# Key search in half-slab portions, listed attention places, and four DOWN slabs put behind the other group's output projection, in a two-layer decoder kernel

## The chip, the cores and the metric

The kernel runs as one program on one NeuronCore of a Trainium2 chip. The metric is the device time of one execution in microseconds (us); lower is better. Everything below is float32 data; matrix products are made from a high and a rest part of each operand.

## The reference, cut to what matters

Two decoder layers over a prompt of 1024 tokens and 8 sample groups of 4 tokens, width 1024. The change touches the second (odd) layer only:

```python
h = x @ w_in                                     # odd mixer: C (pooling) and D (sparse attention)
pooled = multiscale_pool(ext, pos)               # trailing windows 2, 4, 8, 16
c_out = einsum('ntgc,gcd->ntgd', pooled, c_w) * c_scale
# D, per query: indexer scores, the best 256 keys (prompt; 129 for a sample), softmax over those alone
score = einsum('nth,nths->nts', wi, relu(einsum('nthd,nsd->nths', qi, ki_all)))
_, idx = lax.top_k(where(admissible, score, -inf), k_sel)
att = softmax(q . k[idx] * ATT_SCALE) . v[idx]
x = layer_norm(ALPHA * x + concatenate([c_out, att]) @ w_out, ln_mix_g, ln_mix_b)
# conv FFN: up-projection to 2 x 2816, causal width-3 convolution, gated, down-projection
hc = causal_dwconv(concatenate([hist, x @ w_up]), conv_w) + conv_b
x = layer_norm(ALPHA * x + (silu(hc[..., :2816]) * hc[..., 2816:]) @ w_down, ln_ffn_g, ln_ffn_b)
```

## The kernel before, in words

**Slabs.** The weights are cut into slabs of 128 output rows, and the whole run is a list of 398 slab steps (`SLAB_OF`, `GROUP_OF`, `DEPTH_OF`). SyncE loads slab n into RAW, ScalarE writes its high part WH (L1119), GpSimd the rest WL (L1617, two depth rows at a time), and TensorE makes three products for each 128-row depth chunk (`slab_chunk`, L700, L701, L704). Two PSUM banks alternate, so that slab n+2 starts only when VectorE or ScalarE has emptied slab n (`slab_ready`).

**Groups.** Tokens are in two column groups: GA, the first 512 prompt tokens, and GB, the other 512 and the 32 sample tokens (544 columns). The odd layer's FFN over GA (pass 2) starts at step F1A = 238 and has 76 slabs in blocks of nb = 4, 6, 6, 6: each block 2nb UP slabs (convolved by the taps L1909 and L1912, gated into HHA and HLA, L2031) and 8 DOWN slabs of depth nb, whose sums go to Z (L1955). A name "F1A+36" below is that slab. F1A+8 to +15, +28 to +35, +48 to +55 and +68 to +75 are DOWN. After it come O1B, 8 slabs of GB's output projection, and F1B, GB's own FFN (pass 3), 76 slabs.

**What is put beside the slabs.** Every engine's program calls `beside(n, end)` at the middle (end 0) and at the end (end 1) of slab n. During pass 2 this carries, for GB's attention:

- the key search `best` on VectorE: MAX8 (L2260) and MATCH_REPLACE8 (L2258) in turn, 64 steps over the 640 scores of query block 4 and 64 over the 768 of block 5, as many after each slab's end as the table `TOP45` says;
- the search of the sample tokens, `S_ROUNDS` (L2228, L2230), the same for 32 rows of 544 scores;
- the thresholds of blocks 6 and 7: a bisection in which VectorE updates a bound tk (L2302 to L2346) and ScalarE counts the scores above it (signs, L1331), in turn, one step at each place in `STEPS67`;
- 16 attention units; unit r begins at half slab 74 + 4r of the pass (`B_FIRST`, `B_PERIOD`) and goes through logits (TensorE), row maximum (L2382), exponent (ScalarE, PRB, L1385), reciprocal (L2388), turned probabilities, values (L964), and the kept result XL (`att_rest`, L2394, waited for by TensorE before the bank is used again);
- `blocked` (L2209): 64-partition copies that spread the sample queries into block-diagonal arrays, QIs after F1A+1 and QBs after F1A+8.

**The join.** After the 76th slab TensorE makes the C mixer's four products of GB (`c_mixed`, L999, from pooledB), ScalarE and VectorE keep them as XH and XL (`c_kept`, `c_rest` L2401), the 8 slabs of O1B run, then the norm of their result: sums of Z and its squares over the rows (`norm_sums`, L753 to L771), statistics, mean and deviation spread over the partitions (`norm_spread`), and per row centred (GpSimd), scaled (VectorE), given gain and shift as XH (ScalarE, L1218), and the rest XL (VectorE, L2010). Only then can the first slab of F1B multiply. The final norm of GA's FFN result (norm 5) is made during O1B and F1B, behind those slabs.

The order on each engine is the order of its program, written out by hand through these tables; nothing is scheduled at run time. A wait on one engine holds all that stands behind it on that engine.

Of the kernel before, what the change touches and what calls it, by code (L numbers as in the profile page):

```python
# [111 lines left out]
NORM_GROUP = (GA, GB, GA, GB, GA, GA, GB, GB)  # L112
NORM_END = (O0[0] + 7, O0[1] + 7, F0B - 1, O1A - 1, I1B - 1, O1B - 1, F1B - 1, STEPS - 1)
NORM_PARAM = (0, 0, 1, 1, 2, 3, 2, 3)
NORM_FINAL = (5, 7)
NORM_PLAIN = (0, 1, 2, 3, 4, 5)
X_ROWS = {q: KD * (1 + x) for x, q in enumerate((0, 1, 2, 3, 4, 6))}
# [97 lines left out]
def build(nc, io):  # L215
    with ExitStack() as ctx:
# [479 lines left out]
        def _(pe):  # L696
# [77 lines left out]
            def ffn(pz, blocks):  # L774
                gr = pz % 2
                hh, hl = ffn_place(pz)[3:]
                for n, nb, c in blocks:
# [206 lines left out]
            def c_mixed(g, gr):  # L984
# [1643 lines left out]
```

## Time and profile before

| | |
|---|---|
| time, median of 3 runs | 2619.81 us (2618.88 to 2620.03) |
| the profiled execution's own time | 2628.06 us |
| its span in the trace | 2626.3 us |
| TensorE (PE) busy | 2483.4 us, 95% |
| VectorE (DVE) busy | 1426.6 us, 54% |
| GpSimd (POOL) busy | 1384.9 us, 53% |
| ScalarE (ACT) busy | 1169.9 us, 45% |
| mean granted TensorE clock | 0.973 |
| chain that ended last: PE, DVE, ACT | 28%, 10%, 2% of the span |

The span is the time from the first to the last instruction that the profiler recorded. A busy share is a mean over stages with different limits; the stretches of pass 2 and of the join stand apart in the rows below. Busy TensorE time is at the clock that was granted then: the same products take twice as long where the clock is 0.5.

### The profile page before, as it was taken

To read this page: it belongs to the slowest core of one execution; us is meant where nothing else is said; L and a number is where in the kernel's file an instruction comes from. 1 tells how busy PE (TensorE), PEld (TensorE's weight loads), DVE (VectorE), ACT (ScalarE), POOL (GpSimd) and SP (SyncE) were. 2 spreads that over 40 slices of the span, in tenths; PEclk is the share of its full clock that TensorE was granted. 3 is DMA by queue.
4 is the path that set the end of the run, shared out by engine and by line. 5 is a ranking of instruction groups with operands and counts; after the bars stand their busy time and mean duration, and the time that the engine had idled before them with its cause. 6 is when DMAs were issued, how large, how long until landed. Compare 5 with 4: busy or idle time off the path is not lost. (4 is left out here: it accounts for less than half of the span.)

```text
span 2626.3 us, 40568 instructions
## 1 busy us (share of the span) xinstructions
PE 2483.4 (95%) x15758; PEld 2188.5 (83%) x15758; DVE 1426.6 (54%) x2335; ACT 1169.9 (45%) x1956; POOL 1384.9 (53%) x1970
## 2 busy tenths in 40 slices
PE   8999999999998998999999988899799998999997
PEld 8999887888898788989889865666577787999997
DVE  2333566322466577663457547988854455443345
ACT  3211345333443534454544456666586634333233
POOL 3322566455476964454477877333233365555564
PEclk9999989999999999999999999999899998999998
DMA  3111222233223222222134332464112222223222
GB/s 141 41 42 42 90 80 95 89 97 96 92 85 103 84 85 63 83 64 82 63 96 135 105 97 83 125 186 152 49 57 99 81 97 74 89 79 93 87 87 83
DMA packets 100650, 234.44 MB, mean 89 GB/s; under 512 B 15530, under 2 KB 36554, under 8 KB 100074
## 3 DMA queue, kind: packets, MB, share of 16 engines
q1 hardware_dynamic: 88928, 209.90, 25.4%
q10 hardware_dynamic: 11530, 21.94, 2.3%
q8 instruction: 125, 2.05, 0.3%
q14 instruction: 67, 0.55, 0.1%
HBM read 218.35 MB, written 13.45 MB: 88 GB/s over the span
## 5 line engine op out<-in xcount | busy, mean ns | idle before, releaser
L1617 POOL TENSOR_TENSOR WL<-RAW,WH 128x256 fp32r<-128x256 f32 x1432 | 1118.1, 811 | 1196.6 <-ACT WH L1119 1196.2
L700 PE MATMUL PS<-XH,WH 128*128 128x272 f32 (+3 forms) x3288 | 1050.9, 330 | 34.7 <-DVE XL L2010 10.6
L701 PE MATMUL PS<-XL,WH 128*128 128x272 f32 (+3 forms) x3288 | 1033.9, 325 | 0.0
L704 PE MATMUL PS<-XH,WL 128*128 128x272 f32 (+3 forms) x3288 | 864.5, 325 | 0.1
L700 PEld LDWEIGHTS PS<-XH,WH 128*128 128x128 f32 x3288 | 625.3, 190 | 105.9 <-issue 56.0
L1119 ACT ACTIVATE WH<-RAW 128x1024 fp32r<-128x1024 f32 (+2 forms) x398 | 386.5, 971 | 627.2 <-DMA RAW<-in_slabs 601.5
L701 PEld LDWEIGHTS PS<-XL,WH 128*128 128x128 f32 x3288 | 624.9, 190 | 38.6 <-issue 1.0
L704 PEld LDWEIGHTS PS<-XH,WL 128*128 128x128 f32 x3288 | 556.3, 190 | 41.1 <-POOL WL L1617 0.5
L700 PE MATMUL PS<-HH,WH 128*128 128x272 f32 (+1 forms) x880 | 262.8, 313 | 18.4 <-DVE HL L2031 14.6
L701 PE MATMUL PS<-HL,WH 128*128 128x272 f32 (+1 forms) x880 | 260.2, 310 | 0.0
L704 PE MATMUL PS<-HH,WL 128*128 128x272 f32 (+1 forms) x880 | 216.0, 311 | 0.0
L1896 DVE TENSOR_SCALAR cvB<-extB,fpar 128x560 f32<-128x560 f32 x88 | 58.3, 662 | 251.2 <-POOL extB L1729 192.8
L700 PEld LDWEIGHTS PS<-HH,WH 128*128 128x128 f32 x880 | 167.0, 190 | 32.1 <-DVE HL L2031 15.9
L1958 DVE TENSOR_TENSOR Z<-Z,PS 128x512 f32<-128x512 f32 (+1 forms) x96 | 67.6, 704 | 213.3 <-PE PS L704 212.3
L701 PEld LDWEIGHTS PS<-HL,WH 128*128 128x128 f32 x880 | 166.8, 189 | 7.7
L704 PEld LDWEIGHTS PS<-HH,WL 128*128 128x128 f32 x880 | 145.3, 190 | 7.3 <-POOL WL L1617 0.2
L1909 DVE SCALAR_TENSOR_TENSOR cvB<-PS,fpar,cvB 128x510 f32<-128x510 f32 x44 | 32.9, 749 | 151.1 <-ACT carry L1267 151.1
L1273 ACT ACTIVATE extB<-PS 128x272 f32<-128x272 f32 (+2 forms) x264 | 65.8, 323 | 110.0 <-PE PS L704 110.0
L1662 POOL TENSOR_TENSOR Z<-Z,sqb 128x512 f32<-128x512 f32 (+1 forms) x64 | 92.9, 1468 | 13.6 <-ACT sqb L1196 13.6
L1331 ACT ACTIVATE signs<-SC,tk 128x896 int8<-128x896 f32 (+1 forms) x62 | 73.1, 1180 | 55.6 <-DVEq L2363 55.6
L700 PE MATMUL PS<-HHA,WH 128*128 128x512 f32 x176 | 75.3, 428 | 16.5 <-DVE Z L1955 9.2
L1909 DVE SCALAR_TENSOR_TENSOR cvA<-PS,fpar,cvA 128x510 f32<-128x510 f32 x44 | 32.9, 748 | 103.5 <-ACT carry L1267 95.1
(336 smaller groups left out, 3198.4 us busy)
## 6 DMA issues: line engine op xcount, KB each, us to landing
RAW<-in_slabs SPq DMA_DIRECT2D x268, 512.0 KB, 3.5
RAW<-in_slabs SPq DMA_DIRECT2D x96, 384.0 KB, 3.1
RAW<-in_slabs SPq DMA_DIRECT2D x36, 256.0 KB, 2.7
KP<-in_ck SPq DMA_DIRECT2D x16, 256.0 KB, 3.3
VP<-in_ck SPq DMA_DIRECT2D x16, 256.0 KB, 3.3
KP<-in_cv SPq DMA_DIRECT2D x16, 256.0 KB, 3.0
VP<-in_cv SPq DMA_DIRECT2D x16, 256.0 KB, 3.3
xb_rows<-spill ACTq DMA_DIRECT2D x8, 272.0 KB, 4.5
```

The lines of the kernel that those rows point to most:

```text
L700: pe.matmul(o, WH[n % 3][:, k, :], hi(k)[:, c], start=first, stop=False)
L701: pe.matmul(o, WH[n % 3][:, k, :], lo(k)[:, c], start=False, stop=False)
L704: mm = pe.matmul(o, WL[n % 3][:, k, :], hi(k)[:, c], start=False, stop=last)
L1119: act.activation(WH[n % 3][:, 0:kc, :], RAW[n % 3][:, 0:kc, :], ACT.Copy).then_inc(w_hi, 1)
L1273: ins = act.activation(dst, src_, ACT.Copy)
L1331: ins = act.activation(out, SC[b], ACT.Sign, scale=tk[:, SG, x:x + 1], bias=tk[:, CAND, x:x + 1], accum_out=total)
L1617: pool.tensor_tensor(WL[n % 3][:, rows, :], RAW[n % 3][:, rows, :], WH[n % 3][:, rows, :].bitcast(F32), ALU.subtract).then_inc(w_lo, 1)
L1662: pool.tensor_tensor(z, z, LNS[q][3][:, :], ALU.subtract).then_inc(ln_sub, 1)
L1896: dve.tensor_scalar(out, row[:, 2:2 + w], taps_w[2], taps_w[3], ALU.mult, ALU.add).then_inc(tap_sem, 1)
L1909: dve.scalar_tensor_tensor(out[:, 2:HALF], bank[:, 0:HALF - 2], taps_w[0], out[:, 2:HALF], ALU.mult, ALU.add).then_inc(tap, 1)
L1958: dve.tensor_tensor(by_bank(z, gr), by_bank(z, gr), slot(n), ALU.add).then_inc(evac_done[n % 2], 1)
```

## The change

**The join.** The last four DOWN slabs of pass 2 (depth 6, F1A+72 to +75) are taken out of their place and run after the 8 slabs of O1B. So O1B begins at step 310 and F1B stays at 322. The norm of O1B's result (now norm 5) has its sums after O1B+8, its spread after O1B+9, and its rows during the four DOWN slabs, in the order 4, 5, 6, 7, 0, 1, 2, 3; its first four rows are centred by VectorE and not GpSimd. The C rows of GB (0 to 3) lie in buffers of their own (CHB, CLB), because the place in XH and XL where they stood is still pass 2's hidden data HHA; the norm's output rows 0 to 3 therefore wait for the last DOWN slab (`mm_done`, F1B). GA's final norm (now 6) is summed at F1B+2 to +9. The four `c_mixed` products stand after O1B-2 and O1B-1, two each, and wait no longer for the last attention unit; the loads of pooledB and of the FFN history are issued earlier.

**The key search.** Its steps are split between the two halves of each slab (`halves`), and its tables are new: block 4 also at I1B+15 to +17, before the pass; no step at F1A+8 to +19 but the second half of +7; 3 a slab at +20 to +27; 4 a slab at +28 to +35; 3 at +36 to +45 and 2 at +46.

**Attention and samples.** The begins of the 16 units are listed (`B_BEGINS`): five half slabs apart at first, then six, then 3 or 4 in turn. The sample rounds have another table and what follows them stands one slab later. `blocked` moves from VectorE to GpSimd as multiplications by a mask of halves over all 128 partitions, 8 at F1A+3 and 8 at F1A+12.

```diff
-O1B = F1A + FFN_SLABS
-F1B = O1B + KD
+LATE_ROWS = 4
+O1B = F1A + FFN_SLABS - LATE_ROWS
+F1B = O1B + KD + LATE_ROWS
...
-S_DOTS, S_FIRST = 4, 20
-S_ROUNDS = dict(zip(range(F1A + S_DOTS + 3, F1A + S_FIRST - 1), [2] + [1] * 8 + [2] * 3))
-B_FIRST, B_PERIOD = 74, 4
+S_DOTS, S_FIRST = 4, 21
+S_ROUNDS = dict(zip(range(F1A + S_DOTS + 3, F1A + S_FIRST - 1), (2, 1, 0, 1, 1, 0, 1, 0, 1, 2, 2, 2, 3)))
+B_BEGINS = (74, 79, 84, 89, 95, 98, 102, 106, 109, 113, 116, 120, 123, 127, 130, 134)
...
-TOP45 = dict(zip(list(range(F1A + 2, F1A + 7)) + list(range(F1A + 10, F1A + 42)),
-                 [3, 3, 2, 2, 2] + [1] * 6 + [2] * 3 + [4] * 9 + [5] * 8 + [4, 5, 5, 5, 5, 4]))
+def halves(first, counts):
+    return {(first + x, end): (c + 1 - end) // 2 for x, c in enumerate(counts) for end in range(2)}
+TOP4 = {**halves(I1B + 15, [5, 5, 3]), **halves(F1A + 2, [5, 5, 5, 5, 4, 4]), **halves(F1A + 20, [3] * 7 + [2])}
+TOP5 = {**halves(F1A + 28, [4] * 8), **halves(F1A + 36, [3] * 10 + [2])}
...
+                        if n + s == O1B:
+                            out1_b()
+                        slab(down_at(n, s), hh, hl)
...
-                    pe.wait_ge(ao_lo, 36)
                     if g >= 2:
                         pe.wait_ge(cevac, 4 + g - 1)
...
+                for g in {(O1B - 2, 1): (0, 1), (O1B - 1, 1): (2, 3)}.get((n, end), ()):
+                    c_mixed(g, GB)
...
             ffn(2, ffn_blocks(2))
-            for g in range(4):
-                c_mixed(g, GB)
-            for m in range(KD):
-                slab(O1B + m, rows_of(XH, GB), rows_of(XL, GB), order=[4, 5, 6, 7, 0, 1, 2, 3], ...)
-            norm_sums(6)
-            norm_spread(6)
             ffn(3, ffn_blocks(3))
...
+                if q == EARLY and m == 0:
+                    act.wait_ge(mm_done, F1B)
...
+            def blocked(dst, src, done):
+                for h in range(HEADS):
+                    pool.tensor_scalar(dst(h), src[:, h // 2, HALF:WID[GB]].rearrange("p (s q) -> p s q", s=SEQS),
+                                       own_half[:, h % 2:h % 2 + 1], None, ALU.mult).then_inc(done, 1)
...
+                if (n, end) == (F1A + S_DOTS - 1, 0):
+                    pool.wait_ge(roped, 28)
+                    blocked(lambda h: QIs[:, :, DEC * h:DEC * h + DEC], QIB_, qib_set)
+                if (n, end) == (F1A + S_DOTS + 8, 0):
+                    pool.wait_ge(qb_zero, 4)
...
+                scaled, rest = {(F1B - 2, 0): ((0, 1), (0, 1)), (F1B - 2, 1): ((2, 3), (2,)), (F1B - 1, 0): ((4,), (3,)),
+                                (F1B - 1, 1): ((5, 6, 7), (4, 5, 6, 7))}.get((n, end), ((), ()))
...
+                for top in (TOP4, TOP5):
+                    for u in range(top.get((n, end), 0)):
+                        best(taken[0])
```

**What moves on VectorE at the first DOWN slabs of pass 2.** Before, from the last gated rows of the first block (HLA) to the first two DOWN sums; ssc are the sample scores, QB and QBs the sample queries, hfA the gated rows, Z the sum:

```order
L2230 MATCH_REPLACE ssc<-s_189,ssc 32x544
L2031 TENSOR_TENSOR HLA_157<-hfA,HHA_166 128x512
L2209 COPY QBs_213<-QB__133 64x8x4 x2
L2209 COPY QBs_214<-QB__133 64x8x4 x2
L2209 COPY QBs_215<-QB__133 64x8x4 x2
L2209 COPY QBs_216<-QB__133 64x8x4 x2
L1951 TENSOR_TENSOR Z<-XH,XL 128x512
L1955 SCALAR_TENSOR_TENSOR Z<-Z,PS 128x512
L2228 MAX s_189<-ssc 32x8
L2230 MATCH_REPLACE ssc<-s_189,ssc 32x544
```

The same place after the change (L2308 and L2310 are the sample search, L2338 and L2340 the key search, L2113 makes HLA, L2027 the sum):

```order
L2310 MATCH_REPLACE ssc<-s_190,ssc 32x544
L2338 MATCH_REPLACE SC_151<-m8a,SC_151 128x640
L2340 MAX m8a<-SC_151 128x8
L2113 TENSOR_TENSOR HLA_158<-hfA,HHA_167 128x512
L2023 TENSOR_TENSOR Z<-XH,XL 128x512
L2027 SCALAR_TENSOR_TENSOR Z<-Z,PS 128x512
L2308 MAX s_190<-ssc 32x8
L2310 MATCH_REPLACE ssc<-s_190,ssc 32x544
```

The eight copies are gone from between HLA and the first sum, and two key search steps now stand ahead of HLA.

**What moves on VectorE at F1A+40 and +41.** Before, from HLA to the kept attention result; SC_150 are the key scores, L2313 to L2321 the threshold update that ScalarE's signs wait for, L2394 is `att_rest`:

```order
L2031 TENSOR_TENSOR HLA_155<-hfA,HHA_164 128x512
L2388 RECIPROCAL prc<-psm 128x1 x2
L2258 MATCH_REPLACE SC_150<-m8a,SC_150 128x768
L2260 MAX m8a<-SC_150 128x8
L2258 MATCH_REPLACE SC_150<-m8a,SC_150 128x768
L2260 MAX m8a<-SC_150 128x8
L2258 MATCH_REPLACE SC_150<-m8a,SC_150 128x768
L2313 TENSOR_SCALAR tk<-tk 128x2
L2315 SCALAR_TENSOR_TENSOR tk<-tk 128x2
L2317 TENSOR_TENSOR tk<-tk 128x2
L2321 TENSOR_SCALAR signs_209,tk<-SC_151,tk 128x896 x2
L2321 TENSOR_SCALAR signs_212,tk<-SC_151,tk 128x1024 x2
```

The same place after the change (L2393 to L2401 are the threshold update, L2474 is `att_rest`, L2468 the reciprocal):

```order
L2113 TENSOR_TENSOR HLA_156<-hfA,HHA_165 128x512
L2340 MAX m8a<-SC_151 128x8
L2393 TENSOR_SCALAR tk<-tk 128x2
L2395 SCALAR_TENSOR_TENSOR tk<-tk 128x2
L2397 TENSOR_TENSOR tk<-tk 128x2
L2401 TENSOR_SCALAR signs_210,tk<-SC_152,tk 128x896 x2
L2401 TENSOR_SCALAR signs_213,tk<-SC_152,tk 128x1024 x2
L2474 TENSOR_TENSOR XL<-PS,XH 128x128
L2468 RECIPROCAL prc<-psm 128x1 x2
L2338 MATCH_REPLACE SC_151<-m8a,SC_151 128x768
L2340 MAX m8a<-SC_151 128x8
```

One search step and not five stands ahead of the threshold update, and the kept attention result comes before the reciprocal and the next steps.

**What moves on TensorE between O1B and F1B.** Before, from O1B's last products (XH, WH_59) through the norm's sums (zs and zq are the row sums, sqa the squares, onesd the ones) to F1B's first slab:

```order
L701 MATMUL PS<-XL,WH_59 128x272
L704 MATMUL PS<-XH,WL_56 128x272 x2
L753 MATMUL PS<-zs_247,onesd 128x272 x2
L756 MATMUL PS<-onesd,zs_247 68x1 x8
L761 MATMUL PS<-onesd,zq_248 68x1 x8
L771 MATMUL PS<-sqa_249,onesd 128x272 x2
L700 MATMUL PS<-XH,WH_60 128x272
L701 MATMUL PS<-XL,WH_60 128x272
```

After the change the same sums (L793 to L801) follow one of the four DOWN slabs, and the spread (L811) the next one's end:

```order
L744 MATMUL PS<-HHA_169,WL_56 128x512
L793 MATMUL PS<-zs_246,onesd 128x272 x2
L796 MATMUL PS<-onesd,zs_246 68x1 x8
L801 MATMUL PS<-onesd,zq_247 68x1 x8
L740 MATMUL PS<-HHA_164,WH_60 128x512
L741 MATMUL PS<-HLA_155,WH_60 128x512
...
L744 MATMUL PS<-HHA_169,WL_57 128x512
L811 MATMUL PS<-sqa_248,onesd 128x272 x2
L740 MATMUL PS<-HHA_164,WH_61 128x512
```

A whole DOWN slab of 18 products stands between the sums and the spread, and two more slabs between the spread and F1B.

## Rows read from the trace of the kernel before

**Rows 1.** Stretches: length, busy PE, PEld, DVE, ACT, POOL, granted clock, DMA, GB/s.

```profile
1617.77:1706.11 88.34, 68.00 (x268) 50.38 (x271) 80.15 (x154) 49.68 (x80) 38.24 (x45) 0.90 0.41 128
1748.28:1803.74 55.46, 51.02 (x459) 36.99 (x463) 50.46 (x96) 31.81 (x58) 17.97 (x25) 0.94 0.65 199
1803.74:1916.00 112.26, 88.51 (x454) 66.40 (x456) 91.44 (x189) 73.61 (x148) 31.32 (x44) 0.88 0.16 51
1916.00:2119.63 203.63, 202.85 (x1213) 154.87 (x1214) 94.97 (x182) 133.58 (x239) 74.65 (x100) 1.00 0.26 84
2119.63:2142.86 23.23, 20.27 (x131) 18.30 (x131) 8.98 (x15) 8.20 (x12) 10.83 (x13) 0.93 0.19 62
2179.88:2208.30 28.42, 16.19 (x90) 13.53 (x91) 18.02 (x26) 14.56 (x20) 13.09 (x13) 0.70 0.07 19
```

**Rows 2.** TensorE's waits, 1617.77 to 1916: total us, count, longest.

```profile
PE PS L964 <- DVE XL L2394: 13.9, 2, 12.0
PE PS L700 <- DVE Z L1955: 12.2, 5, 4.4
PE PS L700 <- DVE HLA L2031: 4.4, 2, 2.4
PE PS L964 <- ACT PRB L1385: 3.5, 1, 3.5
```

**Rows 3.** VectorE in time order at F1A+8: start, length, instruction.

```profile
1625.58 0.69 DVE L2031 TENSOR_TENSOR HLA<-hfA,HHA 128x512 fp32r<-128x512 f32 x1
1626.19 6.88 DVE L2209 COPY QBs<-QB__133 64x32 f32<-64x32 f32 x8
```

**Rows 4.** VectorE's search, 1617.77 to 1916: busy us, mean ns, idle before.

```profile
L2260 DVE MAX8 m8a<-SC 128x8 f32<-128x768 f32 (+1 forms) x58 | 52.1, 898 | 1.4
L2258 DVE MATCH_REPLACE8 SC<-m8a,SC 128x768 f32<-128x768 f32 (+1 forms) x58 | 51.2, 883 | 0.0
```

**Rows 5.** VectorE in time order while TensorE is in F1A+38 and F1A+42.

```profile
1819.45 0.16 DVE L2302 TENSOR_TENSOR tk<-tk 128x2 uint32<-128x2 f32 x1 [2.58 <-ACT signs L1331]
1867.82 0.41 DVE L2313 TENSOR_SCALAR tk<-tk 128x2 f32<-128x2 f32 x1
1873.79 0.29 DVE L2394 TENSOR_TENSOR XL<-PS,XH 128x128 fp32r<-128x128 f32 x1
```

**Rows 6.** The copies of L2209 at F1A+8: least, median, most ns; first and last start.

```profile
L2209 DVE COPY QBs<-QB__133 x8: 178/422/2353, 1626.2 to 1632.9; 64x32 f32<-64x32 f32 x8
```

**Rows 7.** GpSimd's small copies: busy us, mean ns.

```profile
L1781 POOL COPY peB<-phist 128x120 f32<-128x120 f32 x4 | 1.2, 291 | 0.0
L1788 POOL COPY pst<-peB 128x15 f32<-128x15 f32 x4 | 3.5, 888 | 2.9 <-ACT peB L1529 2.6
```

**Rows 8.** TensorE's waits, 2119 to 2210.

```profile
PE PS L700 <- DVE XL L2010: 5.7, 6, 3.3
PE PS L771 <- DVE sqa L1993: 4.3, 1, 4.3
PE PS L999 <- DVE XL L2401: 3.0, 1, 3.0
```

**Rows 9.** The load of pooledB: KB, median us to landing.

```profile
pooledB<-pooled_rows ACTq DMA_DIRECT2D x1, 1088.0 KB, 6.6
```

**Rows 10.** VectorE at the end of four slabs of an earlier projection, a norm behind the second.

```profile
1338.28 0.72 DVE L1958 TENSOR_TENSOR Z<-Z,PS 128x544 f32<-128x544 f32 x1 [1.81 <-PE PS L704]
1343.85 0.69 DVE L1955 SCALAR_TENSOR_TENSOR Z<-Z,PS 128x512 f32<-128x512 f32 x1 [1.16 <-PE PS L704]
1352.34 0.69 DVE L1955 SCALAR_TENSOR_TENSOR Z<-Z,PS 128x512 f32<-128x512 f32 x1 [3.49 <-PE PS L704]
1358.81 0.69 DVE L1955 SCALAR_TENSOR_TENSOR Z<-Z,PS 128x512 f32<-128x512 f32 x1 [3.91 <-PE PS L704]
```

**Rows 11.** VectorE keeping two neighbouring norm rows ahead of F1B.

```profile
2196.03 0.72 DVE L2010 TENSOR_TENSOR XL<-XLF,XH 128x544 fp32r<-128x544 f32 x1 [1.00 <-ACT XH L1218]
2197.49 0.72 DVE L2010 TENSOR_TENSOR XL<-XLF,XH 128x544 fp32r<-128x544 f32 x1
```

More of the change, by code:

```diff
@@ L109, with down_at, row_slab, summed_at @@
 assert len(SLAB_OF) == len(GROUP_OF) == len(DEPTH_OF) == STEPS
[L112 to L117, printed above, removed]
+NORM_GROUP = (GA, GB, GA, GB, GA, GB, GA, GB)
+NORM_END = (O0[0] + 7, O0[1] + 7, F0B - 1, O1A - 1, I1B - 1, O1B + 7, F1B + 10, STEPS - 1)
+NORM_PARAM = (0, 0, 1, 1, 2, 2, 3, 3)
+NORM_FINAL = (6, 7)
+NORM_PLAIN = (0, 1, 2, 3, 4, 5, 6)
+X_ROWS = {q: KD * (1 + q) for q in range(6)}
+EARLY = 5
+ROW_ORDER = {q: (4, 5, 6, 7, 0, 1, 2, 3) if q == EARLY else tuple(range(KD)) for q in range(8)}
+OWN_CENTRED = 4
+def down_at(n, m):
+    return n + m + (KD if n < O1B <= n + m else 0)
+def row_slab(q, m):
+    return down_at(O1B - KD + LATE_ROWS, m) if q == 6 else NORM_END[q] - 7 + m
+def summed_at(n):
+    return [n - F1B - 2] if F1B + 2 <= n < F1B + 2 + KD else []
+def centred_before(q):
+    return KD * q - (OWN_CENTRED if q > EARLY else 0)
 def centred_rows(q, n, lag=0):
+    if q == EARLY:
+        return []
     a = n - lag - NORM_END[q] - 2
-    pace = 2 if q in (0, 3, 5) else 1
+    pace = 2 if q in (0, 3) else 1
     return [m for m in range(pace * a, pace * a + pace) if 0 <= m < KD] if a >= 0 else []
@@ L139 @@
 assert sum(S_ROUNDS.values()) == TOPK_S // 8
-assert sum(TOPA.values()) == 2 * BEST and sum(TOP45.values()) == 4 * BEST
+assert sum(TOPA.values()) == 2 * BEST and sum(TOP4.values()) == sum(TOP5.values()) == 2 * BEST
 FIRST_KEY, MASKED = 35, 46
@@ L160, in units_at @@
         p, first, x0, x1 = 2 * (n - F1A) + end, 32, 5, 7
-        begins = [B_FIRST + B_PERIOD * r for r in range(16)]
+        begins = B_BEGINS
     else:
@@ L799, in ffn, with out1_b @@
                     for s in range(2, KD):
-                        slab(n + s, hh, hl)
+                        if n + s == O1B:
+                            out1_b()
+                        slab(down_at(n, s), hh, hl)
+            def out1_b():
+                for m in range(KD):
+                    slab(O1B + m, lambda k: CHB[:, k, :] if k < 4 else XH[:, k, COL[GB]],
+                         lambda k: CLB[:, k, :] if k < 4 else XL[:, k, COL[GB]], order=ROW_ORDER[EARLY],
+                         wait_k=(lambda k: (cevac, 5 + k) if k < 4 else (ao_lo, 36)) if m == 0 else None)
             def odd(gr):
@@ L1450, in beside @@
                             norm_out(q, m)
+                    for m in summed_at(n):
+                        square(6, m)
+                for x in {(F1B - 2, 1): (0, 1, 2), (F1B - 1, 0): (3,), (F1B - 1, 1): (4, 5, 6, 7)}.get((n, end), ()):
+                    norm_out(EARLY, x)
                 k = STEP_AT.get((n, end), MASKED)
@@ L1467, in beside @@
                     act.dma_start(Z[:, :, COL[GB]], xb_rows).then_inc(zb_in, 16)
-                if n == F1A + B_FIRST // 2 + 32 and end:
+                if n == O1B - 4 and end:
                     act.wait_ge(amax, 64)
@@ L2415, in beside @@
                         c_rest(g, GA)
+                for g in {(O1B - 1, 0): (0, 1), (O1B - 1, 1): (2, 3)}.get((n, end), ()):
+                    c_rest(g, GB)
                 if (n, end) == (I1B + 8, 1):
@@ L2420, in beside @@
                         values_kept_b(v)
-                if (n, end) == (F1A + 1, 0):
-                    dve.wait_ge(roped, 28)
-                    blocked(lambda half, h: QIs[half, :, DEC * h:DEC * h + DEC], QIB_, qib_zero, 1, qib_set)
                 if (n, end) == (F1A + S_DOTS + 1, 0):
@@ L2429, in beside @@
                     sample_scores()
-                if (n, end) == (F1A + S_DOTS + 4, 0):
-                    blocked(lambda half, h: QBs[h // 2][half, :].rearrange("p (s r) -> p s r", s=SEQS)[
-                        :, :, DEC * (h % 2):DEC * (h % 2) + DEC], QB_, qb_zero, 4, qb_set)
                 for u in range(S_ROUNDS.get(n, 0) if end else 0):
@@ L2456, in beside @@
                                 norm_rest(q, m)
+                    for m in summed_at(n):
+                        summed(6, m)
+                    if n == F1B - 3:
+                        for x in range(OWN_CENTRED):
+                            own_centred(x)
                     if n == F1A + S_FIRST + 18:
@@ L2476, in _ @@
             in1(GB)
-            ffn(2, 5, ffn_blocks(2))
-            for g in range(4):
-                c_rest(g, GB)
-            dve.wait_ge(kv_out, 96)
-            dve.wait_ge(zb_in, 16)
-            projection(O1B, 6, False)
-            norm_stats(6)
-            norm_rows(6)
+            ffn(2, None, ffn_blocks(2))
             ffn(3, 7, ffn_blocks(3))
```

167 lines of the change are left out of this document (97 added, 70 removed).

## The prediction

> **What bounds the kernel now.** I read the stretches first, cut at slab ends. From F1A+47 on, TensorE is busy 202.85 of 203.63 us: nothing is to be won there. In F1A+8 to +21 it works 68.00 of 88.34 us, in F1A+36 to +46 88.51 of 112.26, and VectorE is busy 80.15 and 91.44 there, so VectorE's queue sets these two stretches; in F1A+28 to +35 TensorE works 51.02 of 55.46 [rows 1]. Then the waits: TensorE waits 13.9 us in two waits for `att_rest`, one of them 12.0, 12.2 in five for a DOWN sum Z, 4.4 for HLA [rows 2]. The time order of VectorE shows why: eight copies of 6.88 us stand right behind HLA and ahead of the first sum [rows 3]; search steps cost 898 and 883 ns, and around F1A+41 `att_rest` stands behind them and behind the threshold update that starts at 1867.82 and holds it until 1873.79 [rows 4, 5]. Last the join: TensorE waits 3.0 for `c_rest`, 4.3 for squares and 5.7 for norm rows [rows 8], and the first slab of F1B takes 28.42 us at a granted clock of 0.70 [rows 1].
>
> **The change part by part.** All terms are against the profiled execution, 2628.06 us; the median of the runs shown is 8.25 lower, and I subtract the sum from that.
>
> F1A+8 to +21, 88.34 us. VectorE's 80.15 lose the copies (6.9) and 12 of the 16 search steps that ran in this stretch (the other four come back by +7's second half and +20), 12 x 0.88 = 10.6, the mean of the 640-wide ones lying a little under the two rows: 62.6 are left [rows 1, 3, 4]. The sample rounds stay 16. I keep VectorE's idle time of 8.2 and add 3.5 for new waits, of which two are known: two steps (1.8) now stand ahead of the first HLA. That gives 74.3 and **-14**. Bounds: -6.9, if only the copies count, and -20.3, if TensorE's 68.00 alone are left. What is late next is HLA.
>
> F1A+28 to +35, 55.46 us. Seven of 38 search steps leave, and three of the four that stood at the end of +27 ahead of its HLA. The 4.4 us between TensorE's work and the length go, and a little of the clock, 0.94 [rows 1]: **-5**; bounds 0 and -7.5 (51.02 x 0.94 = 48.0).
>
> F1A+36 to +46, 112.26 us. VectorE loses four of 38 steps (3.8 us) and about two attention units' row work (1.5): 86. The threshold goes to and fro between two engines: an update that ScalarE's signs wait for stood behind four or five steps, now behind one or two, and VectorE's own wait for signs (2.58 at one place [rows 5]) shortens with it. Of its idle time, 112.26 - 91.44 = 20.8, I keep 7: 93, -19. Against it the attention work that the later begins push past +46 comes back where TensorE is the bound: +4.5 (one unit's turn and values, another's logits). **-15**; bounds 0, since the 12.0 wait had the threshold update as well as the steps ahead of it and the update stays there, and -23.8 (TensorE's 88.51).
>
> F1A+47 to the join. No wait before; twelve units now begin 39 half slabs from first to last, 3.5 apart and not 4. VectorE is busy 94.97 and ScalarE 133.58 of 203.63, and an eighth more attention fits: 0. What if it doesn't is the fifth rival.
>
> `c_mixed`. Behind O1B-2 and O1B-1 its results are kept while DOWN slabs run, so the 23.23 us lose the 3.0 without work and the 1.4 of the clock (20.27 x 0.07) [rows 1, 8]: **-4.4**. Its load is issued at the end of O1B-4 and needed two slabs later; a depth-6 slab is 6/8 of 5.57 = 4.2 (spacing of the first two sums in [rows 10]), so 8.4 against 6.6 us to landing [rows 9]. If the load is later, up to 3 comes back.
>
> The norm. Now 28.42 us pass in F1B's first slab [rows 1]. After: the slab itself, 5.57 x 544/512 = 5.9; the norm's own products, for which an earlier norm stands whose parts lay between two slabs, 8.49 + 6.47 - 2 x 5.57 = 3.8 [rows 10]; and a rest. The first four rows by order are kept early, but rows 0 to 3 may be written only when the last DOWN slab is over. They come 1.46 apart [rows 11]: the last at 4 x 1.46 + 0.72 = 6.6, and its product is due at 7/8 of the slab, 5.2. So the rest is between 1.4 and the 5.7 of today's waits [rows 8]; I take 3.5, the middle. 28.42 - 13.2 = **-15.2**; bounds -17.3 and -13, if the four slabs hide all else.
>
> Sums of the final norm of GA at F1B+2 to +9 stand ahead of the first gated rows of F1B: +2 (0 to 4.4, the longest wait for Z today is 4.4).
>
> `blocked` on GpSimd. The trace has no such instruction there. By the nearest small copies one costs 0.29 to 0.89 us [rows 7], on VectorE it was 0.18 to 2.35 [rows 6]; 16 are 4.6 to 14 us in a queue that also makes WL, two slabs ahead. GpSimd is busy 38.24 of 88.34 us [rows 1], so most of it hides: **+3** (0 to 7, half of the 14).
>
> The copies' longest, 2.35 us, against a median of 0.42 lies while GpSimd adds scores [rows 6]. The Trainium skill (SBUF — State Buffer, "Who interferes with whom") says that VectorE's second pair of ports is GpSimd's too, held for a whole instruction by whoever issues first, and that a two-input VectorE instruction blocks a GpSimd one that reads. The spread of the copies agrees with that, seen from VectorE. By the rule each moved piece could wait for one two-input instruction of 0.7 us, 16 x 0.7 = 11 more on GpSimd, an estimate; were half of it to show on TensorE the sum would be 5.5 smaller and the time 2580.
>
> Clock. After waits the granted clock falls: 0.88 and 0.90 in the two worst stretches [rows 1]. In the terms above I took the busy time as it was, and new waits lie where there were none (HLA, the first F1B rows): **+3**, a third of the 0.12 x 88.51 = 10.6 lost at F1A+36 to +46.
>
> Sum: -14 - 5 - 15 - 4.4 - 15.2 + 2 + 3 + 3 = -45.6. The profiled execution would be 2582.5, the median 2619.81 - 45.6 = **2574 us**.
>
> **The rivals.**
> *Waits only move* (2595). In pass 2 the search is merely dealt out anew: 128 steps by 0.89 are 114 us that VectorE must do before the attention needs them, and each half slab's portion now stands ahead of a sum or tap. Then only the copies' 6.9 and the join's 19.6 are won, less 2: -24.5. For it: VectorE is at 91% and 81% of its two stretches. Against: 23 steps leave those three stretches for places (I1B, the first slabs of the pass) that the table gives up to 5 a slab.
> *All waits go* (2550). -20.3 - 4.4 - 23.8 - 4.4 - 18.7 + 2 = -69.6. For it: TensorE's own work in these stretches, 208 us of 256, is what is left. Against: the update still stands ahead of `att_rest`, and rows 0 to 3 still come late.
> *The norm is not hidden* (2582). Of the 28.42 us, 22.5 are not the slab. Four depth-6 slabs last 16.7 and hide no more than that; the missing 5.8, the 4 x 1.46 of the late rows, the slab and the products make 21.3: -7 in place of -15.2. For it: VectorE and ScalarE must also empty the DOWN slabs in between. Against: half of the rows' 9 us overlap F1B's own first half.
> *Denser attention stalls TensorE* (slower, 2658). From F1A+47 on twelve units begin 3.5 half slabs apart. If the exponent of one isn't there when its turned probabilities are due, TensorE waits as it did once, 3.5 us for PRB [rows 2]. The gain is cancelled from 45.6/12 = 3.8 a unit; at twice the price seen, 7.0, it is 84 - 45.6 = +38. For it: in F1A+36 to +46, where units were 4 apart, the waits for PRB and `att_rest` together were 17.4 [rows 2]. Against: 203.63 us of the same pace without a wait once the search was over [rows 1], which with three or four steps a slab is now over at +46 too.
>
> **How the numbers follow.** Chances: the forecast 0.50, waits only move 0.22, all waits go 0.12, norm not hidden 0.06, denser attention 0.10. What a measurement can tell from no change is about 0.2%, 5.2 us. All but the last are faster by more than that: 0.90. At a price between 3.4 and 4.2 a unit the last is within it (0.03), above that slower (0.07). The forecast's own range is 2562 to 2588 (one term of the three largest at its worse or better bound). Half of *all waits go* and all of the second and fourth case belong in the range of 8 in 10: 2552 to 2602.
>
> **What would show it.** No copies on VectorE behind the first HLA of F1A+8, and the first DOWN sums there at slab pace: F1A+8 to +21 near 74 us. F1A+36 to +46 near 93 with waits for `att_rest` under 5 us in sum; near 112 would mean that waits only move. No wait of TensorE for `c_rest`; the first slab of F1B, norm products within the DOWN slabs, under 11 us, all of it waits for rows 0 to 3. GpSimd's masked pieces under 0.9 us each and no new TensorE wait for WL. The forecast is wrong if TensorE's idle time between F1A+47 and O1B is above 10 us, or if GpSimd at F1A+3 and +12 holds WL back by more than 7 us.

## The result, and the profile after

The changed kernel takes 2598.85 us (median of 4 runs, 2593.31 to 2605.95), the kernel before 2619.35 (2618.31 to 2620.03): a ratio of 0.9918, 95% interval 0.9902 to 0.9933. It is 20.5 us faster; 45.6 were forecast.

The stretches of the kernel after, cut at the ends of the same slabs as [rows 1]: F1A+8 to +21, +22 to +27, +28 to +35, +36 to +46, +56 to +71, the 8 slabs of O1B, the four late DOWN slabs, and the first two slabs of F1B. Columns as in [rows 1].

```profile
1609.95:1684.91 74.96, 63.30 (x248) 48.02 (x247) 60.83 (x116) 47.41 (x77) 42.66 (x53) 0.91 0.42 139
1684.91:1734.26 49.35, 44.94 (x244) 31.68 (x245) 41.29 (x83) 35.20 (x58) 18.62 (x26) 0.90 0.58 180
1734.26:1781.93 47.67, 47.62 (x440) 34.98 (x442) 41.86 (x79) 32.96 (x61) 16.28 (x23) 1.00 0.80 247
1781.93:1877.88 95.95, 84.38 (x475) 63.31 (x476) 85.60 (x182) 67.32 (x135) 31.88 (x46) 0.95 0.20 65
1939.39:2087.07 147.68, 134.14 (x821) 103.05 (x820) 54.51 (x101) 84.45 (x147) 41.77 (x60) 0.98 0.24 79
2087.07:2137.00 49.93, 49.93 (x393) 49.61 (x393) 17.47 (x21) 14.10 (x17) 22.02 (x31) 1.00 0.28 87
2137.00:2157.55 20.55, 20.54 (x112) 16.65 (x111) 12.36 (x21) 8.45 (x11) 12.69 (x15) 1.00 0.29 90
2157.55:2177.71 20.16, 15.67 (x98) 15.04 (x99) 11.36 (x17) 12.60 (x18) 8.36 (x16) 0.83 0.16 53
```

The fifth row is the one to stop at. The same stretch, F1A+56 to +71, in the kernel before:

```profile
1977.77:2102.91 125.14, 124.97 (x769) 95.81 (x768) 56.22 (x99) 78.22 (x137) 41.09 (x58) 1.00 0.27 91
```

TensorE was idle there for 0.2 us before; now 13.5 of 147.68 us pass without work, though VectorE is busy for only 37% of it and ScalarE for 57%. TensorE's waits from F1A+47 to +71 in the kernel after (total, count, longest):

```profile
PE PS L1013 <- DVE XL L2474: 10.3, 4, 4.3
PE PS L1028 <- ACT PTB L1445: 3.6, 3, 1.5
PE PS L1013 <- ACT PRB L1433: 1.3, 2, 0.7
PE PS L1013 <- ACT PTB L1445: 0.7, 1, 0.7
```

L1013 turns a unit's probabilities, L2474 is `att_rest`. The longest of these waits, in time order of VectorE and TensorE (a bracket gives the idle time of the engine before an instruction, and what ended it):

```profile
2054.79 0.75 DVE L1981 SCALAR_TENSOR_TENSOR cvA<-PS,fpar,cvA 128x510 f32<-128x510 f32 x1 [7.03 <-ACT carry L1312]
2055.57 0.75 DVE L1984 SCALAR_TENSOR_TENSOR cvA<-PS,fpar,cvA 128x511 f32<-128x511 f32 x1
2056.43 0.69 DVE L2128 SCALAR_TENSOR_TENSOR cvA<-cvA,cvA 128x512 f32<-128x512 f32 x1
2057.16 0.69 DVE L2132 SCALAR_TENSOR_TENSOR hfA<-hfA,cvA 128x512 f32<-128x512 f32 x1
2057.77 0.28 DVE L2474 TENSOR_TENSOR XL<-PS,XH 128x128 fp32r<-128x128 f32 x1
2058.20 1.28 PE L1013 MATMUL PS<-ident,PRB 128*128 128x128 f32 x8 [4.32 <-DVE XL L2474]
```

VectorE had stood idle for 7.03 us. It could not use them for `att_rest`, 0.28 us long, because in its program that stands behind the taps and the gating of the slab, and those waited for the slab's end; TensorE, at the end of the same slab, wanted the PSUM bank that `att_rest` empties. This is a matter of places, not of load.

The table has the length of each stretch, in us, between the ends of the same slabs, in six profiles (the last four are experiments below).

| slabs | before | after | join alone | search alone | begins 4 apart | early att_rest |
|---|---|---|---|---|---|---|
| F1A+8 to +21 | 88.34 | 74.96 | 88.96 | 75.49 | 75.40 | 75.26 |
| +22 to +27 | 42.17 | 49.35 | 42.19 | 49.15 | 49.12 | 49.15 |
| +28 to +35 | 55.46 | 47.66 | 56.78 | 47.79 | 47.78 | 47.70 |
| +36 to +46 | 112.26 | 95.95 | 110.71 | 95.69 | 102.04 | 95.83 |
| +47 to +55 | 61.77 | 61.52 | 61.79 | 61.55 | 61.80 | 60.15 |
| +56 to +71 | 125.14 | 147.68 | 127.46 | 148.02 | 127.58 | 134.08 |
| next 12 slabs | 76.97 | 70.48 | 70.48 | 76.70 | 70.48 | 70.48 |
| F1B, F1B+1 | 34.45 | 20.16 | 20.10 | 33.17 | 19.87 | 19.04 |

The profiled execution after is 34.7 shorter than that of before, more than the 20.5 between the medians, since before's profiled execution lay 8.7 above its median and after's 5.5 below. Of the 34.7, 7.8 lie ahead of F1A+8, 5.4 of these in F1A-202 to -139, whose work is the same in all kernels here and took 322 to 324 us in six profiles and 326 to 328 in the six others. These 5.4 are not the change's. From F1A+8 on the profiles differ by 26.9.

### The profile page after: what moved, and what is told of

Read it like the earlier page. It is cut to its first block and busy times, and to the rows that moved or that the text cites. A ratio compares the mean times of both kernels' runs of the same rounds, so it can differ in the third digit from the quotient of the medians.

```text
span 2591.6 us, 40576 instructions
## 1 busy us (share of the span) xinstructions
PE 2466.9 (95%) x15758; PEld 2177.2 (84%) x15758; DVE 1428.3 (55%) x2323; ACT 1173.6 (45%) x1958; POOL 1397.5 (54%) x1984
## 5 line engine op out<-in xcount | busy, mean ns | idle before, releaser
L740 PE MATMUL PS<-XH,WH 128*128 128x272 f32 (+3 forms) x3224 | 1028.1, 329 | 27.1 <-DVE XL L1895 9.8
L741 PE MATMUL PS<-XL,WH 128*128 128x272 f32 (+3 forms) x3224 | 1013.8, 325 | 0.0
L744 PE MATMUL PS<-XH,WL 128*128 128x272 f32 (+3 forms) x3224 | 848.1, 325 | 0.1
L740 PEld LDWEIGHTS PS<-XH,WH 128*128 128x128 f32 x3224 | 611.5, 190 | 95.9 <-issue 45.5
L741 PEld LDWEIGHTS PS<-XL,WH 128*128 128x128 f32 x3224 | 611.4, 190 | 38.3 <-issue 0.7
L744 PEld LDWEIGHTS PS<-XH,WL 128*128 128x128 f32 x3224 | 544.5, 189 | 40.5 <-POOL WL L1666 0.5
L740 PE MATMUL PS<-HH,WH 128*128 128x272 f32 (+1 forms) x880 | 265.4, 317 | 17.5 <-DVE HL L2113 13.9
L740 PEld LDWEIGHTS PS<-HH,WH 128*128 128x128 f32 x880 | 167.8, 191 | 32.1 <-DVE HL L2113 15.2
L1968 DVE TENSOR_SCALAR cvB<-extB,fpar 128x560 f32<-128x560 f32 x88 | 65.6, 746 | 224.2 <-POOL extB L1801 168.9
L1718 POOL TENSOR_TENSOR Z<-Z,sqb 128x512 f32<-128x512 f32 (+1 forms) x60 | 86.7, 1457 | 10.6 <-ACT sqb L1239 10.6
L2027 DVE SCALAR_TENSOR_TENSOR Z<-Z,PS 128x512 f32<-128x512 f32 (+1 forms) x64 | 45.0, 704 | 83.7 <-PE PS L744 82.7
```

Source lines behind the costliest of these rows:

```text
L740: pe.matmul(o, WH[n % 3][:, k, :], hi(k)[:, c], start=first, stop=False)
L741: pe.matmul(o, WH[n % 3][:, k, :], lo(k)[:, c], start=False, stop=False)
L744: mm = pe.matmul(o, WL[n % 3][:, k, :], hi(k)[:, c], start=False, stop=last)
L1718: pool.tensor_tensor(z, z, LNS[q][3][:, :], ALU.subtract).then_inc(ln_sub, 1)
L1968: dve.tensor_scalar(out, row[:, 2:2 + w], taps_w[2], taps_w[3], ALU.mult, ALU.add).then_inc(tap_sem, 1)
L2027: dve.scalar_tensor_tensor(by_bank(z, gr), by_bank(z, gr), ALPHA, slot(n), ALU.mult, ALU.add).then_inc(evac_done[n % 2], 1)
```

## The experiments

**The join alone.** Search, sample rounds, begins and block copies as before, the rest as after:

```diff
-B_BEGINS = (74, 79, 84, 89, 95, 98, 102, 106, 109, 113, 116, 120, 123, 127, 130, 134)
+B_BEGINS = tuple(74 + 4 * r for r in range(16))
...
-TOP4 = {**halves(I1B + 15, [5, 5, 3]), **halves(F1A + 2, [5, 5, 5, 5, 4, 4]), **halves(F1A + 20, [3] * 7 + [2])}
-TOP5 = {**halves(F1A + 28, [4] * 8), **halves(F1A + 36, [3] * 10 + [2])}
+TOP45 = dict(zip([(F1A + m, 1) for m in (*range(2, 7), *range(10, 42))],
+                 [3, 3, 2, 2, 2] + [1] * 6 + [2] * 3 + [4] * 9 + [5] * 8 + [4, 5, 5, 5, 5, 4]))
+TOP4, TOP5 = TOP45, {}
...
```

> The four late DOWN slabs, the early norm and the moved c_mixed alone; key search, sample rounds, attention places and the 64-partition copies as in the kernel before. My theory: the join's terms (-4.4, -15.2, +2) came true in the profile (8 slabs of O1B, the four DOWN slabs and c_mixed's place 6.5 shorter, F1B's first two slabs 14.3 shorter, F1B+6 to +15 about 4 longer), so about -17 against the kernel before, 2602. Rival: the join gives nearly all of what was measured and the search nothing, -20 or more, 2599 or less. Rival: moving four slabs takes time from attention, whose last units then have less room: -10 or less.

2610.4 us, ratio 0.9957 (0.9940 to 0.9974): -11, less than the -17 of my theory, and close to the last rival's figure. But not by its cause: F1A+56 to +71 is 127.46 with 0.6 us idle, so the late DOWN slabs take no room from attention.

```profile
1973.94:2101.39 127.45, 126.87 (x777) 97.41 (x776) 54.81 (x98) 78.14 (x136) 41.88 (x60) 1.00 0.27 91
```

The 2.3 more than before there are the `c_mixed` products in their new place, which my sum had left out, and F1B+6 to +15 is 7.2 longer (45.32 against 38.15) and not 4: half of it the products of GA's final norm, 3.5, which moved there from O1B+1 and +2.

**The search alone.** The kernel before with the new tables, begins and masked copies:

> The other half: new search tables, listed begins, sample rounds and the masked copies on GpSimd, with the join of the kernel before. My theory: it wins about 31 us in F1A+8 to +46 and loses about 22 in F1A+47 to +71, where units begin 3 or 4 half slabs apart: together -9 against the kernel before, 2610, with TensorE idle 10 to 16 us between F1A+56 and +71. Rival: the late loss comes from the join (moved slabs, earlier loads) and not from the begins: then there is no wait there and the result is about -30, 2589.

2616.85 us, ratio 0.9984 (0.9969 to 0.9998): -4.5. The join is that of before, and +56 to +71 still takes 148.02, with the same waits:

```profile
PE PS L974 <- DVE XL L2417: 9.2, 3, 4.3
PE PS L989 <- ACT PTB L1407: 3.0, 2, 1.5
PE PS L974 <- ACT PRB L1395: 0.6, 1, 0.6
PE PS L974 <- ACT PTB L1407: 0.2, 1, 0.2
```

So the late loss belongs to the begins (or the search) and not to the join. The halves, -11 and -4.5, add up to -15.5; the intervals hold the -20.5 of both.

**Begins four half slabs apart** in the kernel after:

```diff
-B_BEGINS = (74, 79, 84, 89, 95, 98, 102, 106, 109, 113, 116, 120, 123, 127, 130, 134)
-TOP5 = {**halves(F1A + 28, [4] * 8), **halves(F1A + 36, [3] * 10 + [2])}
+B_BEGINS = tuple(74 + 4 * r for r in range(16))
+TOP5 = {**halves(F1A + 28, [4] * 8), **halves(F1A + 36, [4] * 5 + [3] * 4)}
```

> The changed kernel with the begins four half slabs apart as before (74 + 4r), and the last search of block 5 over nine slabs (4,4,4,4,4,3,3,3,3), since unit 4 needs it earlier. My theory: a unit's first turn waits for the kept result of the unit before; three half slabs apart both fall in the same half slab. At four apart TensorE's idle time in F1A+56 to +71 falls from 13.5 to under 3 us and that stretch from 148 to about 130; F1A+36 to +46 gets longer by up to 12 (attention and 4 search steps a slab): -6 to -16 against the changed kernel. Rival: the late waits come from ScalarE's and VectorE's own load, not from the places: then F1A+56 to +71 keeps its 10 us or more of idle time and the whole gets slower.

2584.22 us, ratio to before 0.987 (0.9849 to 0.9891). Its stretches F1A+36 to +46 and +56 to +71:

```profile
1785.22:1887.25 102.03, 87.29 (x494) 65.78 (x496) 90.45 (x189) 70.78 (x144) 32.01 (x44) 0.93 0.19 61
1949.05:2076.64 127.59, 126.88 (x777) 97.44 (x776) 54.80 (x98) 78.37 (x136) 41.87 (x60) 1.00 0.27 91
```

Both went as the theory had it: 20.1 us back in the late stretch, 6.1 lost in the earlier one. Of the 20.1, 12.8 are idle time (13.5 against 0.7) and 7.3 busy time: attention work that the listed begins had pushed there, and the clock of 0.98 (the early `att_rest` below tells the two apart).

**Block copies back on VectorE** (16 copies at F1A+1 and +8 as before, none on GpSimd):

> The changed kernel with the 16 block copies back on VectorE at F1A+1 and +8. My theory: the eight at F1A+8 stand again between HLA and the first DOWN sum, so F1A+8 to +15 becomes 4 to 7 us longer; the eight at F1A+1 are hidden. +5. Rival: GpSimd's masked copies cost as much as they save (they hold back the rest parts WL and slow VectorE's two-input instructions, as HLA's 1.56 us against 0.69): no difference, or faster by up to 3.

2602.21 us, ratio to before 0.9937 (0.9915 to 0.9959) against 0.9918 after: some 5 us slower, which the intervals don't tell apart. The profile does: F1A+8 to +21 is 79.82 us, 4.9 longer than after, and the other stretches are within 1.1 of after. The stretch of this kernel, and VectorE in time order behind its first HLA:

```profile
1613.83:1693.65 79.82, 66.17 (x248) 49.16 (x247) 62.95 (x124) 47.30 (x77) 39.77 (x45) 0.89 0.41 131
```
```profile
1623.32 1.55 DVE L2100 TENSOR_TENSOR HLA<-hfA,HHA 128x512 fp32r<-128x512 f32 x1
1624.80 3.81 DVE L2283 COPY QBs<-QB__134 64x32 f32<-64x32 f32 x8
1628.64 0.69 DVE L2010 TENSOR_TENSOR Z<-XH,XL 128x512 f32<-128x512 f32 x1
```

The copies stand between HLA and the first sum again. HLA's 1.55 us is not due to the masked copies on GpSimd, since it stays without them.

**`att_rest` one half slab earlier**, begins as listed:

```diff
             pair(x0)[:1] + pair(x0 + 1)[1:], pair(x1), pair(x1),
-            pair(x1 + 1)]
+            pair(x1 + (first == 0))]
```

> The changed kernel, its listed begins kept, but att_rest of pass 2 one half slab earlier on VectorE (in the half slab of its values). My theory: with begins three apart a unit's first turn (half slab +5) needs the PSUM bank that the unit before gives free by att_rest (+8 of a unit 3 earlier: the same half slab). One half slab earlier, the waits for XL in F1A+47 to +71 (10.3 us in the profile) fall under 4 us and that region gets 8 to 15 us shorter with its clock. VectorE waits for TensorE's values now, which costs little there (it is busy 44 of 114 us), up to 4 us in F1A+36 to +46. Rival: TensorE then waits at the same turns for ScalarE (PRB, PTB), because eleven gaps of 3.5 half slabs are too short for the chain as a whole: 4 us or less are won.

2583.36 us, ratio to before 0.9865 (0.9844 to 0.9886) against 0.9918 after: some 14 us faster than the changed kernel, by one line that moves 16 instructions. F1A+56 to +71, and TensorE's waits in it:

```profile
1944.19:2078.28 134.09, 130.48 (x821) 101.00 (x820) 54.52 (x101) 84.50 (x147) 42.12 (x61) 1.00 0.25 87
```
```profile
PE PS L1028 <- ACT PTB L1445: 3.0, 2, 1.5
PE PS L1013 <- ACT PRB L1433: 0.6, 1, 0.6
```

The begins are the listed ones, the work is the same, and no wait for `att_rest` is left. The whole late part, F1A+47 to +71, first after and then with this line:

```profile
1877.88:2087.07 209.19, 193.28 (x1167) 146.99 (x1167) 86.10 (x177) 132.29 (x237) 65.13 (x91) 0.98 0.23 74
1884.04:2078.28 194.24, 189.42 (x1167) 145.02 (x1167) 86.18 (x177) 132.50 (x237) 64.99 (x91) 1.00 0.24 80
```

Of the 14.95 us between them 11.1 are idle time of TensorE and 3.9 the clock: the same 1167 products keep it busy for 193.28 us at 0.98 and for 189.42 at 1.00. So the waits had cost their own length and a third of it again, by the lower clock behind them. The early `att_rest` shows the cause: with begins three apart, a unit's turn (its half slab +5) falls into the half slab of the `att_rest` before it (+8 of a unit three earlier). It costs most where that half is a slab's end, behind the taps: so for the units that begin at 98, 116 and 130, with waits of 1.1, 3.4 and 4.3 us; those at 109 and 123 share a middle and did not wait. (The fourth wait, 1.5, is unit 127's, whose turn comes one half after an `att_rest` at an end.) Begins of 74 + 4r have every `att_rest` in a middle. The rival, a chain too short of time as a whole, keeps 3.6 us of waits in F1A+56 to +71.

**No search step at F1A+7.**

```diff
-**halves(F1A + 2, [5, 5, 5, 5, 4, 4]), **halves(F1A + 20, [3] * 7 + [2])
+**halves(F1A + 2, [5, 5, 5, 5, 5]), **halves(F1A + 20, [4] * 3 + [3] * 4 + [2])
```

> The changed kernel with no key search step at F1A+7 (three steps fewer ahead of the first HLA, taken up at +6 and +20 to +22). My theory: two of those steps stand ahead of HLA at F1A+8; the wait of 5.0 us there falls by 1.8 to 2.7, F1A+8 to +21 gets 2 to 4 us shorter, the rest stays. Rival: HLA is late because of ScalarE and GpSimd (HLA itself took 1.56 us in place of 0.69, VectorE had waited 3.0 for ScalarE before its taps): the wait stays within 1 us of 5.

2601.59 us, ratio to before 0.9939 (0.9920 to 0.9957), no different from after. In the profile the wait for HLA at F1A+8 falls from 5.0 to 2.4 us and F1A+8 to +21 to 72.31, as expected; but +28 to +35 becomes 50.34, 2.7 longer, where waits of 2.2 us in sum come up. What one place wins the next gives back. What is left of the wait for HLA in F1A+8 to +21:

```profile
PE PS L740 <- DVE HLA L2113: 2.4, 1, 2.4
```

**Two together** (begins four apart and the early `att_rest`), and the same with no step at F1A+7:

> Begins four apart (and block 5's search over nine slabs) together with the early att_rest. My theory: the waits for XL at F1A+36 to +46 (7.0 and 3.3 us at four apart) shrink by half or more, since att_rest no longer stands behind the next half slab's taps and threshold update: 4 to 8 us faster than four apart alone, about 2578. Rival: VectorE, which bounds this stretch, now waits for TensorE's values with search and taps queued behind it: no gain, or up to 5 us slower.

> The same, and no key search step at F1A+7. My theory: another 2 to 4 us less, in F1A+8 to +15 alone. Rival as for that edit alone: no difference.

2580.53 us, ratio to before 0.9857 (0.9841 to 0.9874), and 2580.43, 0.9858 (0.9842 to 0.9875). The first is called the best version below and beats both kernels; it is some 3.5 us under begins four apart alone (0.9870), a little less than expected, but the intervals of both single edits overlap with its own, so that the runs do not tell the three apart. F1A+36 to +46 takes 98.08 us, 4.0 less than with begins four apart alone, and the waits for `att_rest` (10.3 us there) are gone; but TensorE waits 5.5 us for a tap now. That wait, and VectorE just ahead of the tap:

```profile
PE PS L740 <- DVE cvA L1984: 5.5, 1, 5.5
```
```profile
1843.27 1.15 DVE L2417 TENSOR_SCALAR_CACHE_REDUCE signs<-SC,tk 128x896 int8<-128x896 f32 x1
1844.46 1.28 DVE L2417 TENSOR_SCALAR_CACHE_REDUCE signs<-SC,tk 128x1024 int8<-128x1024 f32 x1
1845.90 0.75 DVE L1981 SCALAR_TENSOR_TENSOR cvA<-PS,fpar,cvA 128x510 f32<-128x510 f32 x1 [0.16 <-DVE signs L2417]
```

This is not the rival: VectorE waits for TensorE's values at none of the three `att_rest` of this stretch, and ahead of this tap it is at work for 12 us with no break above 0.16. The threshold update that had held `att_rest` up with begins four apart (L2393 to L2401) now holds up the next tap, with two search steps and the next update (to L2417) behind it. The step at F1A+7 again makes no difference in the time: F1A+8 to +21 is 3.1 us shorter without it, and F1A+28 to +46 3.3 longer.

**The sample rounds of before**, in the changed kernel and in the best version:

```diff
-S_DOTS, S_FIRST = 4, 21
-S_ROUNDS = dict(zip(range(F1A + S_DOTS + 3, F1A + S_FIRST - 1), (2, 1, 0, 1, 1, 0, 1, 0, 1, 2, 2, 2, 3)))
+S_DOTS, S_FIRST = 4, 20
+S_ROUNDS = dict(zip(range(F1A + S_DOTS + 3, F1A + S_FIRST - 1), [2] + [1] * 8 + [2] * 3))
```

> The changed kernel with the sample rounds of before (2, then 1 a slab, then 2) and the sample work that follows one slab earlier. My theory: the 7.2 us that F1A+22 to +27 got longer are mostly the wait ahead of the sample logits (3.3 us, with the low clock behind it) that moved over the border from +21 to +22; so +22 to +27 goes back to 42 to 44 us and +8 to +21 gets 5 to 8 longer, the sum of both within 2 us of 124.3. Rival: the wait comes from the search steps that now stand at +20 and +21, and the sum gets shorter by 4 us or more.

One run, 2606.07 us, too few to compare its time; its profile can be read. F1A+22 to +27 goes back to 43.01 and +8 to +21 to 78.98, so 4.0 of the 7.2 had indeed only crossed the border between two stretches; their sum is 121.99, 2.3 below after, a little outside what I allowed. What I had not expected: +28 to +35 is 53.62, 6.0 longer, with this wait for HLA:

```profile
PE PS L740 <- DVE HLA L2113: 3.4, 1, 3.4
```

Most of the gain there came from the sample work that moved one slab, not from the search.

> Begins four apart, early att_rest and the sample rounds of before. My theory: as fast as without the last edit, 2580 within 3 us. Rival: the sample work one slab earlier leaves F1A+36 to +46 freer, 4 us or more faster.

2580.35 us, ratio to before 0.985 (0.9833 to 0.9866): no different from the best version. F1A+28 to +35 is 53.48 here too, 4.4 longer than in the best version.

## Why the prediction was wrong

The direction was right and the size twice too big. The steps against the two profiles, from F1A+8 on:

| step | forecast | measured |
|---|---|---|
| F1A+8 to +21 | -14 | -13.4 |
| F1A+22 to +27 | no term | +7.2 |
| F1A+28 to +35 | -5 | -7.8 |
| F1A+36 to +46, with the work pushed out of it | -15 | -16.3 and +1.4 later |
| twelve units 3.5 half slabs apart | 0 | +18.6 |
| `c_mixed` | -4.4 | -4.4 |
| the norm | -15.2 | -10.5 |
| HL at F1B+8 | +2 | +0.7 |
| masked copies | +3 | none seen |
| clock | +3 | in the rows above: 3.9 with the twelve units, 3.6 in the norm |

(From F1A+47 to +71 the kernel after is 22.3 longer: 2.3 are `c_mixed`, by the join alone; 1.4 are 18 more products than with begins four apart, 189.42 us against 188.07 at clock 1.00; 3.9 are the clock behind the waits; and 14.7 are idle time. The last two are the row of the twelve units. `c_mixed`: the first slab of O1B 14.58 before and 7.84 after, and the 2.3. The norm: 28.42 less 14.09 less 3.8 for its products. The last 2.4 of the 26.9 lie behind F1B+15, and no run tells their cause.)

**The step that failed** is "an eighth more attention fits: 0". I read room from busy shares, 94.97 and 133.58 of 203.63 [rows 1], and those were right: VectorE even stands idle for 7 us ahead of the wait. I did not lay the begins beside the lags of the unit. The list has five gaps of three, and `pair(x1 + 1)` less three is `pair(x0)`: that the two fall together can be read from the code. *Denser attention stalls TensorE* was the right rival with the wrong wait: I priced it at 3.5 us for PRB in each of twelve units; it was `att_rest` first, four waits of 10.3 us in sum, and with the clock it came to 1.6 us a unit, well below the 3.8 from which it would have cancelled the gain. TensorE's idle time between F1A+47 and O1B, 15.9 us, is above the 10 that I had named as the sign of being wrong. The early `att_rest`, which leaves begins and work as they are, gives the waits for it back, so this is shown and not only argued. (By its own bounds the forecast's range would have been 2565 to 2589 and not 2562 to 2588.)

**F1A+8 to +35.** The two terms came to -21.2 against -19, but F1A+22 to +27, for which I had put nothing, took 7.2 back; some of that is the wait ahead of the sample logits (L943), which stood in F1A+21 and now comes one slab later, as the sample rounds of before show. In F1A+8 to +21 VectorE's work fell to 60.83 (62.6), and its idle time rose from 8.2 to 14.1 (11.7 forecast). TensorE's waits from F1A+8 to +46 after:

```profile
PE PS L1013 <- ACT PRB L1433: 8.9, 3, 4.1
PE PS L740 <- DVE HLA L2113: 5.0, 1, 5.0
PE PS L740 <- ACT WH L1162: 4.0, 1, 4.0
PE PS L943 <- issue: 3.3, 1, 3.3
PE PS L740 <- DVE Z L2027: 1.7, 1, 1.7
```

The waits for Z nearly went (12.2 before), and others came: HLA 5.0, which the steps ahead of it make 2.6 longer (shown by taking them away), and WH 4.0, for which ScalarE itself had waited 4.8 us for the load of the slab. The copies alone are worth 4.9 of the stretch (shown in the profile by putting them back). That they and the steps add up as a sum of VectorE's time assumed that VectorE was the bound all through; it was so only in places. In F1A+28 to +35 the sign was right for the wrong reason: I counted search steps that leave, but with the sample rounds of before only 1.8 of the 7.8 are left.

**F1A+36 to +46** came out as forecast, with VectorE's work at 85.60 (86). That the sum fits so well is partly luck: VectorE's idle time is 10.4 and not 7, and the work pushed out came back as 1.4 and not 4.5. The waits for `att_rest` of 13.9 us [rows 2] are gone there, and what is left is PRB, 8.9 in three.

**The norm.** Its products cost 3.8 among the DOWN slabs (20.55 against 16.72), as taken. F1B's first slab took 14.09 us in place of 5.9 + 3.5. The slab, and TensorE's waits for the rows in it:

```profile
2157.55:2171.64 14.09, 9.60 (x50) 8.97 (x51) 9.18 (x14) 10.79 (x14) 5.90 (x9) 0.76 0.11 38
```
```profile
PE PS L740 <- DVE XL L2092: 4.3, 3, 2.6
```

VectorE in time order where it keeps the rows (order 4, 5, 6, 7, then 0 and 1); F1B begins at 2157.55:

```profile
2154.57 1.30 DVE L2092 TENSOR_TENSOR XL<-XLF,XH 128x544 fp32r<-128x544 f32 x1 [1.80 <-ACT XH L1263]
2156.03 1.02 DVE L2092 TENSOR_TENSOR XL<-XLF,XH 128x544 fp32r<-128x544 f32 x1 [0.16 <-ACT XH L1263]
2159.92 0.73 DVE L2092 TENSOR_TENSOR XL<-XLF,XH 128x544 fp32r<-128x544 f32 x1 [1.01 <-ACT XH L1263]
2161.39 0.73 DVE L2092 TENSOR_TENSOR XL<-XLF,XH 128x544 fp32r<-128x544 f32 x1
2164.52 1.88 DVE L2092 TENSOR_TENSOR XL<-XLF,XH 128x544 fp32r<-128x544 f32 x2
```

Rows 6 and 7, which should have been early, come 2.4 and 3.8 us after F1B has begun. I take it that four DOWN slabs are too short for the chain of sums, deviation and four rows; no run gave it more. TensorE waits 4.3 us in three, and most of the rest is the clock: it is busy for 9.60 us at 0.76, where the last slab of O1B, of the same kind, took 6.01 at 1.00. So the wait was priced nearly right, and the clock behind it, which I had left to a term for the whole kernel, was not. *The norm is not hidden* was partly true: slab and products took 17.9 us (14.09 and 3.8), less than the 21.3 I gave it. The late loss is the same with and without the join, and the join's stretches are the same with and without the search: the two halves hardly touch each other.

**The other rivals.** *Waits only move*: true of single places (HLA, the step at F1A+7, the tap behind the threshold updates), not of F1A+36 to +46. *All waits go*: no. The masked pieces on GpSimd took 0.36 us in the median and 0.87 at most, and no wait of TensorE for WL appeared. The port rule that I weighed (the Trainium skill, SBUF — State Buffer, "Who interferes with whom") would have made the time 2580; that is 19 too low, for the causes told above, and its price of one two-input instruction for each moved piece does not show in these durations.

## What to carry to other kernels

A busy share says how much work fits into a stretch, not whether an instruction can run when it is wanted: with a fixed order on each engine, put the places of producer and consumer side by side, lag by lag, for each new spacing. Where an engine idles ahead of a wait, look for what stands in front of the awaited instruction in its program; moving that instruction one place forward may be worth more than making room. And a wait that vanishes in one stretch is won only when the next two stretches are read too.

## What the runs showed that was not expected

Two-input instructions of VectorE took two to four times their length at F1A+8 while GpSimd added scores: HLA 1.56 us against 0.69 [rows 3], and the sum's first step 2.86 against 0.69 in the kernel with the copies back on VectorE, where it comes only after the additions:

```profile
1619.44 1.56 DVE L2113 TENSOR_TENSOR HLA<-hfA,HHA 128x512 fp32r<-128x512 f32 x1
1620.92 2.86 DVE L2023 TENSOR_TENSOR Z<-XH,XL 128x512 f32<-128x512 f32 x1
```
```profile
1618.10 5.14 POOL L1732 TENSOR_TENSOR SC<-SC,R 128x1024 f32<-128x1024 f32 x2 [0.68 <-ACT R L1364]
```

The twelve profiles together bear this out for VectorE's TENSOR_TENSOR over 512 columns. With both inputs in SBUF, the 1331 of them beside which GpSimd did nothing took 0.70 us at most; the 176 beside score additions took 1.39 in the median and up to 2.87. With one input in PSUM, 722 ran beside a two-input GpSimd instruction, and none took more than 0.69. The Trainium skill (SBUF — State Buffer, "Who interferes with whom") says that a VectorE instruction with two SBUF inputs contends with a GpSimd one that reads SBUF; these numbers agree. No run took the additions away, so what they cost this kernel is not shown.
